# Decoder block with expert retrieval: the gather phase unrolled, the V rows of a head fetched behind the U rows of the next, and the top-16 search two heads ahead

**Profiler page.** How to read it: one execution, slowest core, us unless ns; L and a number is a source line. 1 busy time by engine, 2 the same in 40 slices (tenths; PEclk the granted TensorE clock), 3 DMA queues, 4 the chain that set the end, 5 groups by cost and what they waited for, 6 DMA issues and landing times. The chain is left out here.

```text
span 2039.9 us, 18327 instructions
## 1 busy us (share of the span) xinstructions
PE 1093.5 (54%) x4914; PEld 556.1 (27%) x4914; DVE 1289.0 (63%) x2962; ACT 332.3 (16%) x942; POOL 1158.0 (57%) x1054
## 2 busy tenths in 40 slices
PE   6999696996666766655555552322233232232232
PEld 6988464582222322222222210100000010000000
DVE  2289556336666666666666666766766666666665
ACT  4231132221101112121111110110101111010101
POOL 2333222124666666676666667667666666667664
PEclk8999798997777888877676766656655656666656
DMA  5222112668999989998989999999999999999996
GB/s 182 91 82 89 71 42 83 252 229 321 358 363 372 362 321 392 356 374 334 383 344 350 353 372 348 365 367 354 374 355 367 342 343 361 365 367 354 348 355 252
DMA packets 185403, 616.66 MB, mean 302 GB/s; under 512 B 17904, under 2 KB 20208, under 8 KB 185216
## 3 DMA queue, kind: packets, MB, share of 16 engines
q0 software_dynamic: 147456, 536.94, 69.4%
q1 hardware_dynamic: 37888, 78.97, 10.6%
HBM read 613.74 MB, written 2.10 MB: 302 GB/s over the span
## 5 line engine op out<-in xcount | busy, mean ns | idle before, releaser
L1272 DVE CUSTOM_DVE_ANT_0 arena<-arena 128x1024 bf16<-128x1024 f32 x512 | 626.8, 1224 | 455.3 <-DMA arena<-in_peer_u,arena 437.4
L1391 POOL DMA_INDIRECT arena<-in_peer_v,arena x512 | 514.5, 1005 | 353.9 <-PE bank L729 193.9
L1391 POOL DMA_INDIRECT arena<-in_peer_u,arena x512 | 528.6, 1032 | 235.7 <-issue 154.1
L729 PE MATMUL bank<-arena 128*32 128x512 f32 x2048 | 401.7, 924 | 351.2 <-DMA arena<-in_peer_v,arena 318.5
L497 PE MATMUL bank<-arena 128*128 128x512 f32 (+4 forms) x960 | 303.3, 471 | 21.9 <-DVE arena L1069 16.9
L718 PE MATMUL bank<-arena 128*128 128x16 f32 x64 | 19.3, 381 | 499.6 <-DVE arena L1292 499.6
L1362 POOL TENSOR_TENSOR w_low<-w_whole,w_high 128x2048 fp32r<-128x2048 f32 x24 | 111.8, 4665 | 247.8 <-ACT w_high L823 247.8
L729 PEld LDWEIGHTS bank<-arena 128*32 128x32 f32 x2048 | 80.1, 144 | 627.1 <-issue 589.1
L497 PEld LDWEIGHTS bank<-arena 128*128 128x128 f32 (+1 forms) x960 | 163.4, 197 | 150.3 <-issue 98.7
L718 PEld LDWEIGHTS bank<-arena 128*128 128x128 f32 x64 | 15.8, 307 | 511.0 <-DVE arena L1292 511.0
L1069 DVE SCALAR_TENSOR_TENSOR arena<-arena 128x512 f32<-128x512 f32 x120 | 137.1, 1143 | 4.3
(11 more groups left out here) (134 smaller groups left out, 1132.3 us busy)
## 6 DMA issues: line engine op xcount, KB each, us to landing
w_whole<-in_w_in SPq DMA_DIRECT2D x11, 2048.0 KB, 7.8
arena<-in_peer_wq SPq DMA_DIRECT2D x8, 2048.0 KB, 11.8
arena<-in_ret_proj SPq DMA_DIRECT2D x4, 2048.0 KB, 15.5
arena<-in_w_out SPq DMA_DIRECT2D x4, 2048.0 KB, 15.4
arena<-in_peer_u,arena POOLq DMA_INDIRECT x512, 6.5
arena<-in_peer_v,arena POOLq DMA_INDIRECT x512, 6.2
arena<-in_conv_proj SPq DMA_DIRECT2D x2, 2048.0 KB, 11.0
arena<-in_w_in SPq DMA_DIRECT2D x2, 2048.0 KB, 17.7
```

Of the source, the lines that this page charges most:

```text
L729: last = nc.tensor.matmul(y[n][32 * c:32 * c + 32, :], lhs_w[:, k, :], v_ring[:, k % SLOTS, n * N:(n + 1) * N], start=False, stop=False)
L1272: nc.vector.tensor_tensor_reduce(out=junk, in0=u_ring[:, k % SLOTS, :], in1=x_cur, scale=1.0, scalar=0.0, op0=ALU.mult, op1=ALU.add, accum ...
L1391: pool.indirect_dma_start(ring[:, k % SLOTS, :], None, table, bass.IndirectOffsetOnAxis(index[:, i * TOP + k:i * TOP + k + 1], 0)).then_in ...
```

**Timings so far.**

| | before |
|---|---|
| median of 3 runs | 2029.3 us (2028.15 to 2030.95) |
| the profiled execution: its time, its span | 2041.69 us, 2039.9 us |
| busy: PE, DVE, ACT, POOL | 54%, 63%, 16%, 57% |
| bytes of the indirect transfers, of all | 536.94 MB, 616.66 MB |
| GB/s over the span | 302 |
| mean of one dot product on VectorE (512 of them) | 1224 ns |

**Computes.**

```python
def block_fn(xb):
    q = (xb @ w_q).reshape(PEER_BLOCK, PEER_HEADS, 2, PEER_DKEY // 2)
    s = jnp.einsum("thpd,hpkd->thpk", q, sub_keys)          # 2 x 128 scores
    s_top, i_top = lax.top_k(s, PEER_TOPK)                   # 16 of each side
    cand = s_top[:, :, 0, :, None] + s_top[:, :, 1, None, :]
    c_top, c_idx = lax.top_k(cand.reshape(PEER_BLOCK, PEER_HEADS, 256), PEER_TOPK)
    ia = jnp.take_along_axis(i_top[:, :, 0], c_idx // PEER_TOPK, axis=-1)
    ib = jnp.take_along_axis(i_top[:, :, 1], c_idx % PEER_TOPK, axis=-1)
    expert = ia * PEER_NKEYS + ib
    gate = jax.nn.softmax(c_top.astype(jnp.float32), axis=-1)
    u = jnp.take(u_tab, expert, axis=0)
    act = jax.nn.gelu(jnp.einsum("thkd,td->thk", u, xb).astype(jnp.float32))
    w = (gate * act).astype(xb.dtype)
    return jnp.einsum("thk,thkd->td", w, jnp.take(v_tab, expert, axis=0))
```

**Change tried.** The order of transfers becomes U of head h, then V of head h-1; so TensorE adds the rows of head h-1 while the dots of head h are taken. The top-16 search of head h+2 is done during head h, cut into pieces by `yield`, two pieces behind each dot; head 0 searches head 1 and head 1 searches heads 2 and 3. What was kept for two heads (expert numbers, exponentials) is kept for four. The gate is scaled behind dot 7, the turned expert numbers are copied behind dot 14. All loops over heads are unrolled, so that buffers are addressed by constants, the copy of a token tile into a buffer of its own is gone, and two semaphore increments of GpSimd around each transfer are gone. The steps beside have four places in a head, behind each of the four `add_rows`, and end their first part at place 22 (head 5.5) where it was place 102 of 16 a head (head 6.4). VectorE takes its share of them behind dots 2, 5, 10 and 13.

```diff
-FIRST_BESIDE = 8
+QUARTERS = 4
+IN_FLIGHT = 4
 EPS = 1e-6
 AHEAD = 30
-HEADS_FROM = 102
+HEADS_FROM = 22
 LOWEST = -3.4e38
 GROUP_ROWS = 8
-KEEP_AT = 9
-ADD_AT = (0, 1, 9, 10)
...
         place = int(max(0.0, at - AHEAD) / (first_head - AHEAD) * HEADS_FROM)
         if at > first_head:
-            place = HEADS_FROM + int((at - first_head) / head * TOP)
-        place = place // TOP * TOP + FIRST_BESIDE + place % TOP * (TOP - FIRST_BESIDE) // TOP
+            place = HEADS_FROM + int((at - first_head) / head * QUARTERS)
         if at <= AHEAD:
             place = -1
         steps.append((place, "unit", stage, i, j, owner))
...
+def routed_in(h):
+    return [1] if h == 0 else [2, 3] if h == 1 else [h + 2] if h + 2 < GROUPS else []
...
             def turn_experts(group):
+                if group > 0:
+                    pe.wait_ge(turned_e_ready, group)
                 pe.wait_ge(wide_e_ready, group + 1)
                 nc.tensor.matmul(bank_e, wide_e, pick, start=True, stop=True).then_inc(bank_e_ready, 1)
             def turn_weights(group):
+                if group + 1 < GROUPS:
+                    pe.wait_ge(turned_e_ready, group + 2)
                 pe.wait_ge(wide_w_ready, group + 1)
                 nc.tensor.matmul(bank_w, wide_w, pick, start=True, stop=True).then_inc(bank_w_ready, 1)
                 last.then_inc(y_done, 1)
-            open_sum(0)
-            turn_experts(0)
-            for place in range(-1, 2 * PH * TOP):
-                if place == PH * TOP:
-                    close_sum()
-                    open_sum(1)
-                if place >= 0 and place % TOP == 0:
-                    turn_weights(place // TOP)
-                if place >= 0 and place % TOP in ADD_AT:
-                    add_rows(place // TOP, ADD_AT.index(place % TOP))
-                if place >= 0 and place % TOP == ADD_AT[-1]:
-                    pe.wait_ge(turned_e_ready, place // TOP + 1)
-                    turn_experts(place // TOP + 1)
+            def pe_beside(place):
                 for at, kind, stage, i, j, _ in steps_beside:
                     if at == place and kind == "unit":
                         pe_unit(stage, i, j, 1)
-            close_sum()
-            with pe.Fori(2, NT) as t:
-                open_sum(t)
-                with pe.Fori(0, PH // 2) as half:
-                    for g in range(2):
-                        group = t * PH + half * 2 + g
-                        turn_weights(group)
-                        for i in range(4):
-                            add_rows(group, i)
-                        pe.wait_ge(turned_e_ready, group + 1)
-                        turn_experts(group + 1)
-                close_sum()
+            turn_experts(0)
+            pe_beside(-1)
+            for h in range(GROUPS + 1):
+                if h > 0:
+                    if (h - 1) % PH == 0:
+                        open_sum((h - 1) // PH)
+                    turn_weights(h - 1)
+                for i in range(QUARTERS):
+                    if h > 0:
+                        add_rows(h - 1, i)
+                    if i == 0 and h + 1 < GROUPS:
+                        turn_experts(h + 1)
+                    if i == 3 and h > 0 and h % PH == 0:
+                        close_sum()
+                    pe_beside(h * QUARTERS + i)
...
-            def softmax(count):
-                act.wait_ge(top_ready, count)
-                A(gate_exp, small["top"], ACT.Exp, bias=soft[:, 0:1], accum_out=soft[:, 1:2]).then_inc(soft_ready, 1)
+            def softmax(group):
+                act.wait_ge(top_ready, group + 1)
+                soft = in_flight("soft", group, 4)
+                A(in_flight("expd", group), small["top"], ACT.Exp, bias=soft[:, 0:1], accum_out=soft[:, 1:2]).then_inc(soft_ready, 1)
...
+            act_beside(-1)
+            for h in range(GROUPS + 1):
+                if h > 0:
+                    keep_weights(h - 1)
+                    for k in range(TOP):
+                        place_weight(k)
+                act_beside(h * QUARTERS)
+                act_beside(h * QUARTERS + 1)
+                for group in routed_in(h):
+                    softmax(group)
+                if h < GROUPS:
+                    tanh(h)
+                act_beside(h * QUARTERS + 2)
+                if h > 0 and h % PH == 0:
+                    copy_sum(h // PH - 1)
+                act_beside(h * QUARTERS + 3)
+                if h > 0 and h % PH == 0:
+                    final_root(h // PH - 1)
...
-            def route(parity, group):
-                pair, rest, vals, keyf = small["pair"], small["rest"], small["vals"], small["keyf"]
+            def route(group):
+                pair, rest, vals, keyf, soft = small["pair"], small["rest"], small["vals"], small["keyf"], in_flight("soft", group, 4)
+                dve.wait_ge(scores_ready, min(group, 2 * PH - 1) + 1)
+                chain(nc.vector.tensor_copy(pair, scores[:, group * 2 * NK:(group + 1) * 2 * NK]))
+                yield
                 for side in range(2):
                     src = pair[:, side * NK:(side + 1) * NK]
                     v8 = [vals[:, side * TOP + 8 * i:side * TOP + 8 * i + 8] for i in range(2)]
                     i8 = [ids[:, side * TOP + 8 * i:side * TOP + 8 * i + 8] for i in range(2)]
                     chain(nc.vector.max(v8[0], src))
                     chain(nc.vector.max_index(i8[0], v8[0], src))
...
+                if group > 0:
+                    dve.wait_ge(soft_ready, group)
                 chain(nc.vector.max(top[:, 0:8], pair_scores))
+                yield
                 chain(nc.vector.max_index(pos[:, 0:8], top[:, 0:8], pair_scores))
+                yield
                 chain(nc.vector.match_replace(rest2, top[:, 0:8], pair_scores, LOWEST))
...
-            def keep_turned(parity, group):
+            def keep_turned(group):
                 dve.wait_ge(bank_e_ready, group + 1)
-                if not isinstance(group, int) or group > 0:
-                    dve.wait_ge(v_used, group * TOP + (SLOTS - TOP))
-                nc.vector.tensor_copy(turned_e[:, parity * TOP:(parity + 1) * TOP], bank_e).then_inc(turned_e_ready, 1)
+                if group >= IN_FLIGHT:
+                    dve.wait_ge(v_used, (group - IN_FLIGHT + 1) * TOP + SLOTS)
+                at = group % IN_FLIGHT * TOP
+                nc.vector.tensor_copy(turned_e[:, at:at + TOP], bank_e).then_inc(turned_e_ready, 1)
...
             def dot(group, k):
                 dve.wait_ge(u_in[k % SLOTS], group * (16 * TOP // SLOTS) + 16 * (k // SLOTS + 1))
-                nc.vector.tensor_tensor_reduce(out=junk, in0=u_ring[:, k % SLOTS, :], in1=x_cur, scale=1.0, scalar=0.0,
+                nc.vector.tensor_tensor_reduce(out=junk, in0=u_ring[:, k % SLOTS, :], in1=xn2[:, group // PH, :], scale=1.0, scalar=0.0,
                                                op0=ALU.mult, op1=ALU.add, accum_out=small["act"][:, k:k + 1]).then_inc(u_used, 1)
                 dve.wait_ge(u_used, group * TOP + (SLOTS + k + 1))
-            def weigh(group, i):
+            def scale_gate(group):
+                soft = in_flight("soft", group, 4)
+                dve.wait_ge(soft_ready, group + 1)
+                chain(nc.vector.reciprocal(soft[:, 2:3], soft[:, 1:2]))
+                chain(TS(small["gate"], in_flight("expd", group), soft[:, 2:3], 0.5, ALU.mult, ALU.mult))
+            def weigh(group):
                 dots, arg = small["act"], small["arg"]
                 chain(TT(arg, dots, dots, ALU.mult))
                 chain(TT(arg, arg, dots, ALU.mult))
                 dve.sem_inc(arg_ready, 1)
...
-                dve.wait_ge(soft_ready, group + 1)
-                chain(nc.vector.reciprocal(soft[:, 2:3], soft[:, 1:2]))
-                chain(TS(small["gate"], gate_exp, soft[:, 2:3], 0.5, ALU.mult, ALU.mult))
                 dve.wait_ge(tanh_ready, group + 1)
                 chain(STT(arg, small["th"], 1.0, dots, ALU.add, ALU.mult))
-                chain(TT(weights[:, i * TOP:(i + 1) * TOP], arg, small["gate"], ALU.mult))
-                if not isinstance(group, int) or group > 0:
+                chain(TT(weights, arg, small["gate"], ALU.mult))
+                if group > 0:
                     dve.wait_ge(bank_w_ready, group)
-                TT(wide_w.rearrange("p (j k) -> p j k", j=GROUP_ROWS), weights[:, i * TOP:(i + 1) * TOP].unsqueeze(1).broadcast_to([P, GROUP_ROWS, TOP]),
+                TT(wide_w.rearrange("p (j k) -> p j k", j=GROUP_ROWS), weights.unsqueeze(1).broadcast_to([P, GROUP_ROWS, TOP]),
...
+            keep_turned(0)
+            for h in range(GROUPS):
                 restart_chain()
-                if h == PH:
-                    dve.wait_ge(tile_set, 2)
+                routes = itertools.chain(*(route(group) for group in routed_in(h)))
+                pieces = 2 if len(routed_in(h)) > 1 else 1
                 for k in range(TOP):
                     dot(h, k)
```

(154 more changed lines are left out.)

25 lines of the change are left out of this document (12 added, 13 removed).

**Predicted.** The prediction took transfers to bound the gather phase; 44 us over 26 quiet heads plus 4 at the end less 5 in the first six gave 43 us gained, so 1986 us, 8 in 10 between 1930 and 2040.

**Effect.** Change in run time: +13.8%.

| | before | after |
|---|---|---|
| median | 2028.8 us (2028.15 to 2030.95) | 2309.0 us (2303.67 to 2314.8) |
| ratio | | 1.138 (95% interval 1.1342 to 1.1417) |
| span of the profiled execution | 2039.9 us | 2302.2 us |
| GB/s over the span | 302 | 268 |

The account below looks back on a forecast made before the run.

Parts of the forecast that it names:

- the dots would come 2.4 us apart: Gather phase: search pieces between the dots of the first two thirds space them 2.4 us instead of 1.3.
- the last U transfer of a head be issued some 4 us late: U transfers 9 to 16 wait for dots 1 to 8; the last is issued some 4 us late.
- the queue hides half of it: U transfers: a queue 6.1 us deep from issue to dot hides about half of the some 4 us.
- the pacing: Search pieces between dots delay U transfers 9 to 16, costing 2 us a head against 3.7 us gained.
- the wait ahead of V transfer 9: Gather phase: V transfer 9 waits for the same head's weights; taking this off the path gains 3.7 us a head.
- 5 us off for the first six heads: First six heads: VectorE waits behind dots 10 and 13 for TensorE's units; 5 us taken off the gain.
- counted heads 6 to 12 as quiet ones: These heads fall among 26 quiet heads, each gaining 1.7 us net, 44 us together.
- The way to the other side that was named: Heads with steps beside: waits behind dots 10 and 13 chain three engines 8 us each; about 2055 us; slower 0.23.

**Why the prediction was wrong.**

The prediction was 1986 us, faster; the kernel took 2309.0 us instead of 2028.8, a ratio of 1.138.

**The main cause: the pieces of the top-16 search between the first dots.** GpSimd issues in program order, and its U transfers 9 to 16 of a head wait for the slots that dots 1 to 8 free. With two pieces of the search behind each of these dots a slot comes free about every 2.4 us instead of every 1.3. Moving the pieces behind dots 9 to 16, with nothing else changed, gave 2083.8 us: 225 of the 280 us lost. With the whole search behind the weights it was 2115.5 us.

- **That the dots would come 2.4 us apart and the last U transfer of a head be issued some 4 us late was foreseen (it was 5.0 us); that the queue hides half of it was wrong.** The 6.1 us from issue to dot were read as a queue full of earlier transfers, that is as a reserve. They are mostly latency. In the kernel after, V transfer 4 of a quiet head was issued when its forerunners had been 2.2 us apart, more than the 1.4 us in which 512 KB move at 375 GB/s, so hardly a queue can have stood ahead of it; it still took 6.0 us until TensorE could begin:

```profile
1608.32 1.87 POOL L1400 DMA_INDIRECT arena<-in_peer_v,arena  x1 [0.30 <-issue]
1610.50 0.94 POOL L1400 DMA_INDIRECT arena<-in_peer_v,arena  x1 [0.30 <-issue]
...
1616.54 3.64 PE L739 MATMUL bank<-arena 128*32 128x512 f32 x16 [29.72 <-DMA arena<-in_peer_v,arena]
```

  The median from issue to landing of all U transfers (us, last figure) hardly moved either; first the kernel before, then the kernel after:

```profile
arena<-in_peer_u,arena POOLq DMA_INDIRECT x512, 6.5
...
arena<-in_peer_u,arena POOLq DMA_INDIRECT x512, 6.4
```

  So a late issue is a late landing, nearly one for one. In heads 13 to 29 the kernel after had 116.4 us of GpSimd waiting for dots, where the kernel before had 3.2 us, and these 17 heads took 115.5 us longer. The prediction put 2 us a head on the pacing and 3.7 us of gain against it; measured was a loss of 6.8 us a head. Of it 5.0 us lie in the U transfers (26.7 us against 21.7) and 1.8 in the V transfers (27.2 against 25.4): the first three of these were issued slowly beside the dots that were left over, so the fourth came 6.6 us behind the first instead of 4.1.

- **That the wait ahead of V transfer 9 is worth 3.7 us a head, because it is a wait for the weights, was wrong.** V transfer 9 needs the slot of transfer 1, which is free once TensorE has added the first four. In 12 of the 16 heads 13 to 28 of the kernel before, the weights did come last; in the other four it was the landing of V transfer 4. V transfer 4, the operands made from the weights and the first set of rows in one head of the first kind, then the first set in one of the second:

```profile
1150.73 0.96 POOL L1391 DMA_INDIRECT arena<-in_peer_v,arena  x1 [0.30 <-issue]
...
1156.29 3.50 ACT L962 ACTIVATE arena<-arena 128x32 f32<-128x32 f32 x16
...
1157.30 3.64 PE L729 MATMUL bank<-arena 128*32 128x512 f32 x16 [1.26 <-ACT arena L962]
...
1533.14 3.64 PE L729 MATMUL bank<-arena 128*32 128x512 f32 x16 [2.26 <-DMA arena<-in_peer_v,arena]
```

  But the landing is only just ahead of the weights. TensorE began the first set 6.6 us (mean) behind the issue of V transfer 4; with the weights long ready, it waited for the landing in all 16 heads, and began 6.3 us behind the issue in the kernel with the new order and the whole search behind the weights, and 5.7 us behind it in the kernel after. So 0.4 to 0.9 us of the 3.7 could be had; the rest is the transfer's latency and 3.6 us of adding, which stand there in either order. The prediction's own rates left less room, too: the 16.8 MB of a head take 46.9 us at 358 GB/s and 44.7 us at 375. And the period of a head didn't show even this gain. The run with the old order of transfers restored from head 15 on, and ScalarE and TensorE in the order that fits it, took 2108.6 us (1.0381 of before, 1.0351 to 1.0411), against 2115.5 us (1.0398, 1.0364 to 1.0432) with the new order. With the old order back the weights came last in all of heads 15 to 28, and a quiet head took 46.3 us, against 46.8 us with the new one.

- **The heads with work beside were priced wrongly.** The prediction took 5 us off for the first six heads and counted heads 6 to 12 as quiet ones, with a gain. Heads 0 to 5 took 384.1 us instead of 328.3, with one set of V rows still to be moved. Heads 6 to 12 took 425.6 us instead of 352.3: besides the pacing, the first piece of each search waited for its scores, 50.6 us in 7 waits, with 15 dots behind it; how the loss divides between the two wasn't separated. With the pieces behind dots 9 to 16 these seven heads took 346.5 us. The wait of VectorE for TensorE at the last piece of the search (274.9 us in all heads) looks like the loss and isn't: with that piece alone held back until after the weights, so that dots 12 to 15 were free of it, the kernel took 2303.2 us; and with the whole search behind the weights VectorE waited 157.6 us for the same matmuls in heads 13 to 29, where a quiet head took 46.8 us.

- **The way to the other side that was named was real, but not the main one.** VectorE was to wait for TensorE's units at two places of its program, behind dots 10 and 13 counted from 0, 8 us in each head with work beside; with the 3.7 us of gain eaten up this ended at 2055 us. While GpSimd issued heads 2 to 5 there were such waits in the kernel after, 42.3 us in 4, all behind these dots (11 and 14 counted from 1), where the kernel before had none. The two largest:

```profile
683.85 0.69 DVE L1160 TENSOR_TENSOR arena<-bank,arena 128x512 f32<-128x512 f32 x1 [16.97 <-PE bank L502]
...
751.46 0.69 DVE L1167 TENSOR_TENSOR arena<-bank,arena 128x512 f32<-128x512 f32 x1 [18.17 <-PE bank L502]
```

  What they cost wasn't tried. They can't explain the 115.5 us of heads 13 to 29, which have none.

**What stays open.** 2.5% remain in the best of these kernels (2083.8 us). Heads 0 to 5 took 367.7 us in it and 328.3 us before, in two parts. In all kernels tried, head 0 still searches head 1 and head 1 searches heads 2 and 3 between dots, and from 442 to 575 us GpSimd waits for dots there, 61.7 us in 16 waits, against 13.4 us in one wait before. That the same pacing is at work is likely, but moving these searches wasn't tried. Heads 2 to 5, whose pieces already lie behind dots 9 to 16, took 234.4 us instead of 207.2; there VectorE still waited for TensorE's units, 37.0 us in 4 waits, and GpSimd for dots 15.9 us, with none of either before. Whether the one brings the other is open as well. The old order of transfers was tried only with the search behind the weights and from head 15 on.

**What to carry to other kernels.**

Work that is moved into the gaps of a loop isn't free when an instruction of that loop frees a buffer slot for a queue that issues in order: put it behind those instructions whose slots aren't needed soon. Before a wait is priced, look not only at what ends it but at what would end it next: here the weights came last in 12 of 16 heads, and the landing of the rows stood less than 1 us ahead of them, so 3.7 us were never to be had. And a long wait is a cause only if something that sets the period stands behind it: VectorE's largest, 274.9 us for one matmul of TensorE a head, wasn't.

When two engines' orders are changed together, undo them together: the old order of transfers alone looked 85 us dearer until ScalarE and TensorE had theirs back as well.

**What the runs showed of the hardware.**

GpSimd's issue of an indirect transfer took 0.94 us undisturbed and about 1.9 us when it began just behind the start of a dot on VectorE. From one quiet head of the kernel after:

```profile
1603.80 1.22 DVE L1296 CUSTOM_DVE_ANT_0 arena<-arena 128x1024 bf16<-128x1024 f32 x1
1603.88 1.95 POOL L1400 DMA_INDIRECT arena<-in_peer_v,arena  x1 [0.30 <-issue]
...
1605.98 1.22 DVE L1296 CUSTOM_DVE_ANT_0 arena<-arena 128x1024 bf16<-128x1024 f32 x1
1606.14 1.88 POOL L1400 DMA_INDIRECT arena<-in_peer_v,arena  x1 [0.31 <-issue]
```

With dots back to back most issues fell into step with them: in heads 13 to 29 of the kernel before 11 of 544 took over 1.6 us. With pieces between the dots the first three V transfers of a head were held, about 3 us a head, and the mean issue of a V transfer rose to 1134 ns from 1005 ns. The Trainium skill, "SBUF — State Buffer", section "Who interferes with whom", says that a VectorE instruction with two SBUF inputs contends with a GpSimd instruction that reads SBUF, and that the first to issue blocks the other; the trace agrees: the issue at 1603.88 ended 0.81 us behind the end of the dot (1605.02), which is near its undisturbed length.

A gathered 512 KB transfer took 6.0 us from the start of its issue (1610.50) to its use by TensorE (1616.54), with its forerunners 2.2 us apart and so hardly a queue ahead of it. The Trainium skill, "DMA: Bandwidth & Descriptors", section "Anatomy of one DMA — SWDGE (gpsimd) path", gives a fit of 2.0 us plus bytes over 436 GB/s; the estimate by it is 3.2 us, and the measurement, 6.0 us, decides for these transfers.
